# The first four gate products and their tanh, taken during the third mixer's last jobs

**Trace summary.** The page is one execution under the profiler, slowest core; times in us unless marked ns, Lnnn a source line. Parts: engine busy times, 40 slices in busy tenths (PEclk is TensorE's granted clock), DMA queues, the critical chain, the costliest instruction groups (busy, mean ns, idle before and its releaser), DMA issues.

```text
span 2432.5 us, 48773 instructions; the slowest of 8 cores (2409.6 to 2432.5 us)
## 1 busy us (share of the span) xinstructions
PE 1953.1 (80%) x13882; PEld 1053.7 (43%) x13882; DVE 1375.1 (57%) x3629; ACT 1310.4 (54%) x2434; POOL 1076.0 (44%) x1700
## 2 busy tenths in 40 slices
PE   1678886777887699998777878676777867999897
PEld 0344544444554344443333454453545533444343
DVE  3357766778757622224564576677787673222265
ACT  3357776677866522223444678677787762222243
POOL 3143635633442345544560655354534334455343
PEclk7899997789998699999998999888999977999999
DMA  9958978799999846735967887877999895566154
GB/s 229 146 88 132 148 128 159 125 150 160 151 144 152 179 39 79 78 38 136 190 149 95 110 148 125 143 149 146 152 164 150 133 183 85 57 74 83 61 147 148
DMA packets 942573, 313.20 MB, mean 129 GB/s; under 512 B 896572, under 2 KB 925288, under 8 KB 941928
## 3 DMA queue, kind: packets, MB, share of 16 engines
q1 hardware_dynamic: 795872, 258.29, 57.1%
q0 software_dynamic: 144288, 49.16, 19.8%
q10 hardware_dynamic: 2152, 2.64, 0.6%
HBM read 139.97 MB, written 26.23 MB: 68 GB/s over the span
## 4 chain that ended last, share of the span: by engine, by line
PE 47%; DVE 12%; issue 11%; SPq 10%; DMA 8%; ACT 5%; POOL 4%; POOLq 1%; DVEq 1%; ACTq 0%
PE ps L650 14%; DMA arena<-arena 7%; PE ps L657 7%; SPq L1794 6%; PE ps L734 5%; DVE arena L1210 4%; PE ps L696 3%; PE ps L669 3%; PE ps L747 3%; PE ps L879 3%; DVE arena L1207 3%; PE ps L740 2%; PE ps L839 2%; PE ps L853 2%; POOLq L612 1%
## 5 line engine op out<-in xcount | busy, mean ns | idle before, releaser
L1207 DVE TENSOR_SCALAR_CACHE_REDUCE arena<-ps,arena 128x1024 f32<-128x1024 f32 (+7 forms) x384 | 374.1, 991 | 135.3 <-PE ps L855 74.0
L650 PE MATMUL ps<-arena 128*128 128x512 bf16 x1536 | 366.0, 381 | 14.7 <-SPq L612 14.7
L1015 ACT ACTIVATE arena<-arena 128x1152 bf16<-128x1152 f32 (+15 forms) x256 | 303.1, 1200 | 129.8 <-DMA arena<-arena 75.7
L1009 ACT ACTIVATE arena<-arena 128x1152 bf16<-128x1152 f32 (+15 forms) x256 | 306.0, 1201 | 98.1 <-DVE arena L1203 77.5
L1390 DVE SCALAR_TENSOR_TENSOR arena<-arena,ps 128x512 f32<-128x512 f32 x192 | 132.0, 688 | 385.4 <-ACT arena L1079 383.2
L1079 ACT ACTIVATE arena<-ps 128x512 f32<-128x512 f32 x192 | 114.7, 597 | 412.1 <-PE ps L657 412.1
L1210 DVE TENSOR_SCALAR_CACHE_REDUCE arena<-ps 128x1024 f32<-128x1024 f32 (+1 forms) x224 | 205.3, 954 | 100.7 <-PE ps L839 100.4
L853 PE MATMUL ps<-arena 128*128 128x512 bf16 (+3 forms) x640 | 193.3, 376 | 73.6 <-DVE arena L1207 70.0
L1542 POOL TENSOR_TENSOR arena<-arena 128x512 f32<-128x512 f32 x96 | 122.1, 1272 | 284.7 <-ACT arena L948 284.2
L734 PE MATMUL ps<-arena 128*128 128x512 bf16 x832 | 220.5, 416 | 28.9 <-DMA arena<-arena 13.3
L650 PEld LDWEIGHTS ps<-arena 128*128 128x128 bf16 x1536 | 150.8, 98 | 197.6 <-issue 18.3
(11 more groups left out here) (187 smaller groups left out, 3494.9 us busy)
## 6 DMA issues: line engine op xcount, KB each, us to landing
arena<-w_in POOLq DMA_DIRECT2D x68, 256.0 KB, 6.9
arena<-x SPq DMA_DIRECT2D x32, 512.0 KB, 10.4
arena<-arena SPq DMA_TRANSPOSE x700, 3.8
x_scr<-arena SPq DMA_DIRECT2D x16, 512.0 KB, 3.4
arena<-x_scr SPq DMA_DIRECT2D x16, 512.0 KB, 4.9
out<-arena SPq DMA_DIRECT2D x16, 512.0 KB, 3.4
u_scr<-arena SPq DMA_DIRECT2D x14, 512.0 KB, 3.2
arena<-u_scr SPq DMA_DIRECT2D x14, 512.0 KB, 7.8
```

The costliest lines, as they stand in the source:

```text
L650: pe.matmul(PS(pg), WG[wb][:, kc, br, :], hT[:, kc, tb * 512:(tb + 1) * 512], start=kc == 0, stop=kc == 7)
L1009: act.activation(out=PBV(n, m)[:, 0:N], in_=SB[s_slots(n)[m]][:, 0:N], func=AF.Exp, scale=-1.0, bias=last_min(n, m), accum_out=dcol).then_ ...
L1015: act.activation(out=PB[slot4(n)][:, 0:N], in_=SB[s_slots(n)[0]][:, 0:N], func=AF.Exp, scale=-1.0, bias=last_min(n, 0)).then_inc(s_P.h, s_ ...
L1207: ins = dve.tensor_scalar(out=out, in0=ps, scalar1=rsl[:, i:i + 1], scalar2=start, op0=ALU.mult, op1=ALU.min, accum_out=min_col(n, m, came ...
```

**Starting point.**

| what | value |
|---|---|
| measured time, median of 3 | 2431.83 us |
| profiled execution: its own time, span of its slowest core (core 1) | 2435.06 us, 2432.5 us |
| spans of the 8 cores | 2409.6 to 2432.5 us |
| mean granted TensorE clock of the 8 cores | 0.915 to 0.929 |
| busy: PE, VectorE, ScalarE, GpSimd | 80%, 57%, 54%, 44% of the span |
| share of the chain that ended last: PE, VectorE, DMA | 47%, 12%, 8% |
| gate matmuls (L650), 1536 in all | 366.0 us, 381 ns each |
| branch projections (L657), 768 in all | 197.5 us, 380 ns each |
| gate tanh (L1079), 192 in all | 114.7 us, 597 ns each |
| loads of the mixers' outputs from DRAM (L1797), 14 of 512 KB | 7.8 us median from issue to landing; 5.3 us for the last two of the first layer |

**Reference program.**

```python
h = rms_norm(x, norm_pre[l])
u = h @ w_in[l]
(..., a_z, ..., b_z, ..., c_z, g) = jnp.split(u, split_points, axis=-1)
oa = diff_attention(...)              # mixer a
ob = mla_attention(...)               # mixer b
oc = sliding_window_attention(...)    # mixer c
gates = jax.nn.sigmoid(g).reshape(B, S, N_BRANCHES, D_MODEL)
y = (gates[:, :, 0] * ((oa * jax.nn.silu(a_z)) @ w_br_a[l])
     + gates[:, :, 1] * ((ob * jax.nn.silu(b_z)) @ w_br_b[l])
     + gates[:, :, 2] * ((oc * jax.nn.silu(c_z)) @ w_br_c[l]))
x = x + rms_norm(y @ w_out[l], norm_post[l])
x = x + jax.nn.sigmoid(x @ w_ple_gate[l]) * (p[l] @ w_ple_proj[l])
```

**Change tried.** Steps 0 to 3 of the gate stage lose their 8 gate matmuls and their tanh. These are done in the attention stage, at the ends of PE's slots 22, 24, 26 and 28 of mixer c, into banks 6 and 7; ScalarE takes each tanh one slot later into one of four tiles of their own in SBUF, where it stays until VectorE reads it in the gate stage. The branch projections of these four steps, and all of steps 4 to 95, stay where they were.

```diff
+AHEAD = 4
+AHEAD_AT = {NA + NB + 22 + 2 * k: k for k in range(AHEAD)}
...
+    Tfirst = [vf32(o_sz + 8192 + 2048 * k, 512) for k in range(AHEAD)]
...
                         if n >= 4:
                             pe.wait_ge(s_ac.h, s_ac.at(l, n - 4))
-                        for kc in range(8):
+                        for kc in range(8 if n >= AHEAD else 0):
                             pe.matmul(PS(pg), WG[wb][:, kc, br, :], hT[:, kc, tb * 512:(tb + 1) * 512], start=kc == 0, stop=kc == 7)
...
+        def first_gate(k):
+
+            if k == 0:
+                pe.wait_ge(s_w1[0].h, s_w1[0].at(l, 0))
+                pe.wait_ge(s_ev.h, s_ev.at(l, ("cq", 3, 3)))
+            if k >= 2:
+                pe.wait_ge(s_th.h, s_th.at(l, k - 2))
+            tb, br = k // 3, BR[k % 3]
+            for kc in range(8):
+                mm = pe.matmul(PS(6 + k % 2), WG[0][:, kc, br, :], hT[:, kc, tb * 512:(tb + 1) * 512], start=kc == 0, stop=kc == 7)
+            mm.then_inc(s_gh.h, s_gh.mark(l, k))
+
         for n in range(NSLOT):
             np_ = len(pieces(JOBS[n])) if n < NJ else 1
...
                 if n < NJ:
                     for u in AFTER[(n, p)]:
                         project(pe, l, u)
+            if n in AHEAD_AT:
+                first_gate(AHEAD_AT[n])
...
+            if n - 1 in AHEAD_AT:
+                k = AHEAD_AT[n - 1]
+                act.wait_ge(s_gh.h, s_gh.at(l, k))
+                act.wait_ge(s_Od.h, s_Od.at(l, "b", 7, 3))
+                act.activation(out=Tfirst[k], in_=PS(6 + k % 2), func=AF.Tanh, scale=0.5).then_inc(s_th.h, s_th.mark(l, k))
...
-            for n in range(96):
+            for n in range(AHEAD, 96):
                 act.wait_ge(s_g.h, s_g.at(l, n))
-                if n >= 2:
+                if n >= AHEAD + 2:
                     act.wait_ge(s_ac.h, s_ac.at(l, n - 2))
                 act.activation(out=Tsb[n % 2], in_=PS(2 * (n % 4)), func=AF.Tanh, scale=0.5).then_inc(s_tg.h, s_tg.mark(l, n))
...
             for n in range(96):
-                dve.wait_ge(s_tg.h, s_tg.at(l, n))
+                if n < AHEAD:
+                    dve.wait_ge(s_th.h, s_th.at(l, n))
+                    dve.wait_ge(s_g.h, s_g.at(l, n))
+                else:
+                    dve.wait_ge(s_tg.h, s_tg.at(l, n))
...
-                dve.scalar_tensor_tensor(out=pr[n % 6], in0=Tsb[n % 2], scalar=1.0, in1=PS(2 * (n % 4) + 1), op0=ALU.add, op1=ALU.mult
+                dve.scalar_tensor_tensor(out=pr[n % 6], in0=Tfirst[n] if n < AHEAD else Tsb[n % 2], scalar=1.0, in1=PS(2 * (n % 4) + 1), op0=ALU.add, op1=ALU.mult
```

More of the change, by code:

```diff
@@ L319, in emit @@
     s_g = sem("gate_matmul")
+    s_gh = sem("first_gate_matmuls")
+    s_th = sem("first_gate_tanh")
     s_tg = sem("gate_tanh")
```

**After the run.** The edit hardly moved the run time (+0.22%).

The changed kernel takes 2437.09 us (median of 21 runs beside 21 of the kernel before, whose median is again 2431.83 us). The ratio is 1.0022, with a 95% interval of 1.0013 to 1.0031: slower by 5.3 us, where 2425.3 us had been forecast. The profiled execution took 2433.59 us, and its slowest core is core 2.

What follows compares the result with a forecast made beforehand. TensorE was taken to bound the gate stage and VectorE mixer c's last jobs; 11 us gained less 4.5 us paid in mixer c gave 6.5 us, so 2425.3 us, range 2419 to 2436 us.

Steps and rivals of the forecast that it cites:

- the gain: Gate stage: eight matmuls fewer in four steps, less a load wait, saves 5.5 us a layer, 11 us in all.
- a wait of about 1 us for the last outputs loaded from DRAM: Gate stage, third step: asks for the mixers' outputs at about 850 us, they land near 851, waits about 1 us.
- the price of one product: Mixer c's last jobs: a gate product at half clock, 3.34 us, delays the next scores by about 2.4 us.
- the clock would come back and stay: Mixer c, first layer: first product at half clock raises the clock, next ones hold it; 3.3 us there, 1.2 in second.
- strongest other side: Mixer c: clock stays at half, eight products each delay VectorE 2.4 us, 19 us against 11, 2440 us; slower 0.16.
- a product at full clock: Mixer c's last jobs: a gate product at full clock, 1.73 us, pushes the next scores past use by about 0.3 us.

**Why the prediction was wrong.**

**The main cause.** The four gate products moved into the third mixer cost more there than they save in the gate stage, because nearly all of them ran at half clock, each as one block of eight matmuls ahead of the scores that VectorE, the limit of those slots, was about to need. The stretch of the mixer's last twelve jobs, in which they stand, went from 25.87 us to 34.5 us in the mean of eight cores and two layers (+8.65), while the gate stage's start gave back 5.6 us. With only these matmuls left out the stretch took 25.87 us again and the kernel 2420.1 us beside 2430.6 us of the kernel before; with only these matmuls added to the kernel before the stretch took 34.8 us (median) and the kernel 2448.6 us.

**Right: the gain.** The prediction took 6.9 us of gate matmuls a layer out of a stage bound by TensorE, less a wait of about 1 us for the last outputs loaded from DRAM, and put 5.5 us a layer. Measured: 5.6 us, with a wait of 1.49 us for that load in the slowest core. The step is right; that the size is so close is partly luck, since 6.9 less 1 is 5.9, and the last 0.4 us has no term behind it; it happens to make up for a wait that was longer than forecast.

**Right: the price of one product.** It said that one product (its eight matmuls) at half clock pushes the next scores past their use by 2.4 us. VectorE's idle time ahead of a reduction was 2.35 us, and four products made the stretch 9.8 us longer (35.65 against 25.87 us) in the cores where all ran at half clock.

**Wrong, and decisive: the clock would come back and stay.** The prediction expected one product at half clock in the first layer, whose work would raise the clock, and seven at full clock held up by one another. The first half of this happened: in the slowest core the scores behind each product took 0.61 us, full clock. The second did not. There TensorE was busy for 1.70 us in the 3.41 us behind a product, and the granted clock fell from 1.00 to 0.50 as the next product began. The products came 6.9 us apart, and each one began about when the clock had fallen again, so that product after product met the low level. Of the 48 products in the six cores with full records, 42 took 2.92 to 3.58 us, at half clock for most or all of their length, and 6 took 1.89 us. A cost of 4.5 us over two layers was forecast, and 17.3 us was measured. The prediction named this as its strongest other side, with 19 us of cost and 2440 us in all, and gave it too small a chance; yet in the kernel before the clock falls to half in these very slots, after 4 us (808 to 812 us) in which TensorE was busy for 1.58 us, and that should have weighed more. The busy rows of these 4 us (core 1; the clock is the number behind the five engines; the next row, from 812 us, has 0.53):

```profile
808.00:810.00 2.00, 0.64 (x8) 0.30 (x4) 1.90 (x11) 1.76 (x5) 0.40 (x2) 1.00 0.76 155
810.00:812.00 2.00, 0.94 (x12) 0.61 (x12) 1.90 (x10) 1.48 (x5) 0.81 (x2) 1.00 0.99 187
```

The page "TensorE: Matmul & The Clock Gate" of the Trainium skill, section "HAM oscillation — how this bites in real kernels", describes bursts of matmuls shorter than the waits between them, whose clock falls again in each wait, so that every burst starts cold. The trace agrees on the pattern: 0.50, 1.00, 0.50, 1.00 in neighbouring stretches. It differs in what lay between the bursts, since TensorE's longest wait there was 1.71 us and it worked for half of the time; the measurement decides.

**Wrong in size: a product at full clock.** It was put at 0.3 us, because the scores were thought ready a microsecond ahead of their use. By that margin itself the 3.34 us of a product at half clock give 2.3 us and the 1.73 us at full clock give 0.7, not 0.3, and 0.7 to 0.8 was measured. When two matmuls were added in each of eight slots to keep the clock up, four products at 1.89 us made the stretch 28.99 us, 3.1 us longer, or 0.78 us each; in the changed kernel two products at full clock stood 5.18 us apart, where two slots take 4.3 to 4.5 us (core 1, first layer):

```profile
810.15 1.89 PE L916 MATMUL ps<-arena 128*128 128x512 bf16 x8
...
815.33 1.89 PE L916 MATMUL ps<-arena 128*128 128x512 bf16 x8
```

With this price and the clock at full throughout, the sum would have been 11 - 6.2 = 5 us faster (an estimate); with the clock as it was it is slower.

**What the runs rule out.** ScalarE's four tanh cost nothing in these slots: with the tanh there and the matmuls gone, all 16 stretches (eight cores, two layers) were 25.86 to 25.89 us. Nor is the amount of matmul work too large for these slots as such: cut in pieces of three, three and two matmuls, placed where TensorE waits for VectorE, the same work left the stretch at 25.88 us (median) and the kernel took 2420.5 us beside 2430.6. Placed behind all scores, where TensorE idles until the barrier, it took 2419.3 us.

**Block and clock.** Both matter, and the runs show each by itself. With the products whole and the clock kept up by added matmuls, VectorE's waits for scores fell from 9.8 to 4.6 us (the slowest core of either kernel) and the ratio to the kernel before from 1.0022 to 0.9985. With the products in pieces the granted clock stayed at 1.00 in ten of the 16 stretches; in the other six, 8 to 15 of the 32 matmuls ran at half clock, and the stretch grew by only 0.1 to 0.6 us. What stays open is what the pieces would cost with all 32 matmuls at half clock: TensorE was busy for the whole of a 10.1 us part in which 11 of them ran so, and had no time left.

**What to carry to other kernels.**

Work moved into the gaps of a stage that another engine limits is not priced by its length at full clock: read the granted clock in that very stretch, and ask how long the block keeps the instructions behind it from the limiting engine. Cut it to the length of one gap (here two or three matmuls of 512 columns, 0.6 to 0.8 us at full clock) and put it where the engine waits, or put it behind the last instruction that the limiting engine needs; the same 32 matmuls a layer made the stretch 8.65 us longer as four blocks, at most 0.6 us longer in pieces, and no longer when they stood behind it. And when a forecast hangs on the clock, give both levels a chance each, since a block every few microseconds can meet the low level every time.

**What the runs showed of the hardware that was not expected.**

More work on TensorE made the changed kernel faster: 16 otherwise useless matmuls a layer, spread over eight slots, raised the granted clock to 1.00 after the first product at the latest, brought the stretch of the mixer's last twelve jobs from 35.4 to 30.6 us (medians) and the ratio to the kernel before from 1.0022 to 0.9985. Where the clock stood when a product began decided the cost of the same instructions: in the changed kernel the four of the 16 stretches in which two of the four products ran at full clock took 31.4 to 31.7 us, and the others 34.9 to 36.0 us.
